# HGRN turns, output products and bias set-up reordered on TensorE in a two-layer decoder step

## What was changed

In a turn, the products of the samples are issued behind the blocks of all four heads. The output products take the two heads of a pair in turn, product by product, where one head's eleven products stood before the other's; their results lie in different halves of the output partitions. The set-up of the compressed branch's bias reads 128 columns of one line of one-hots per product, with four products in the four groups of 32 rows, each to a bank of its own. The rows of the samples are made once over 1032 columns in six products, and VectorE copies the window, the new tokens and the compressed positions out of them. The product for the prompt's bias lines moves from the set-up to the rows, and the wait for the rows' bias moves from in front of tiles 52 to 78 to behind them.

```diff
@@ -309,8 +313,8 @@
 
         place[0] = setup_at
         line_hot = sb([32, 384])
-        pc_hot = sb([32, 16, 2, P])
-        s_hot = sb([P, 2, L_END])
+        pc_line = sb([P, PC_LINE])
+        s_line = sb([P, S_LINE])
         pc_mask = sb([P, 2, 16])
         lines = mixt[0:12].rearrange("p t n -> p (t n)")[:, 0:384]
 
@@ -961,28 +965,29 @@
 
         def pool_setup(pool):
             pool.wait_ge(chunk_done.sem, first["even", 0])
-            for dst, name in ((line_hot, "line_hot"), (pc_hot, "pc_hot"), (s_hot, "s_hot"), (pc_mask, "pc_mask"),
+            for dst, name in ((line_hot, "line_hot"), (pc_line, "pc_line"), (pc_mask, "pc_mask"), (s_line, "s_line"),
                               (s_bias, "s_mask"), (s_biasn, "s_own"), (pc_some, "pc_some"), (pages, "page_table")):
                 pool.dma_start(dst, dram[name]).then_inc(setup_loaded.sem, 16)
 
         def pe_setup(pe):
             setup_loaded.wait(pe, NSETUP)
-            nc.tensor.matmul(ps[0:12, 4, 0:384], relb4[0:32, :], line_hot[:], start=True, stop=True)\
-                .then_inc(toep_done.sem, 1)
-            for n in range(16):
+            pe.wait_ge(tok_ready.sem, 1)
+            for k in range(4):
                 for a in range(2):
-                    c = 24 * n + 12 * a
-                    last = nc.tensor.matmul(ps[:, 6, c:c + 12], pc_hot[:, n, a, :], relb4[0:32, :], start=True, stop=True)
+                    for q in range(4):
+                        r, y, c = slice(32 * q, 32 * q + 32), P * a + 16 * (15 - 4 * q - k), 24 * k + 12 * a
+                        last = nc.tensor.matmul(ps[:, 4 + q, c:c + 12], pc_line[r, y:y + P], relb4[r, :], start=True, stop=True,
+                                                tile_position=(32 * q, 0))
             last.then_inc(toep_done.sem, 1)
 
         def pe_setup_rows(pe):
             rb_ready.wait(pe)
-            pe.wait_ge(toep_copied.sem, 3)
-            pe.wait_ge(tok_ready.sem, 1)
-            for c in range(0, L_END, 512):
-                w = min(512, L_END - c)
+            pe.wait_ge(toep_copied.sem, 2)
+            nc.tensor.matmul(ps[0:12, 7, 0:384], relb4[0:32, :], line_hot[:], start=True, stop=True)
+            for c, w in ((0, 512), (512, 512), (PAST, TS)):
                 for k in range(2):
-                    last = nc.tensor.matmul(ps[0:S_ROWS, 4 + c // 512, 0:w], rb[:, k, :], s_hot[:, k, c:c + w],
+                    y = c + 4 - 4 * k
+                    last = nc.tensor.matmul(ps[0:S_ROWS, 4 + c // 512, 0:w], rb[:, k, :], s_line[:, y:y + w],
                                             start=(k == 0), stop=(k == 1))
             last.then_inc(toep_done.sem, 1)
 
@@ -997,22 +1002,25 @@
         def dve_setup(dve, chain):
             setup_loaded.wait(dve, NSETUP)
             dve.wait_ge(toep_done.sem, 1)
-            nc.vector.tensor_copy(lines, ps[0:12, 4, 0:384]).then_inc(toep_copied.sem, 1)
-            dve.wait_ge(toep_done.sem, 2)
             for a in range(2):
-                src = ps[:, 6, 0:384].rearrange("p (n a h) -> p a h n", a=2, h=12)[:, a]
+                src = ps[:, 4:8, 0:96].rearrange("p q (k a h) -> p a h q k", a=2, h=12)[:, a]
+                mask = pc_mask[:, a, :].rearrange("p (q k) -> p q k", q=4).unsqueeze(1)
                 for at_, heads in BY_HALF:
                     m = len(range(12)[heads])
-                    last = nc.vector.tensor_tensor(pc_bias[:, a, at_:at_ + m, :], src[:, heads, :],
-                                                   pc_mask[:, a, :].unsqueeze(1).broadcast_to([P, m, 16]), ALU.add)
+                    last = nc.vector.tensor_tensor(pc_bias[:, a, at_:at_ + m, :].rearrange("p h (q k) -> p h q k", q=4),
+                                                   src[:, heads], mask.broadcast_to([P, m, 4, 4]), ALU.add)
                 last.then_inc(toep_copied.sem, 1)
 
         def dve_setup_rows(dve, chain):
-            dve.wait_ge(toep_done.sem, 3)
-            whole = s_bias[:, 0:1536].rearrange("p (a n) -> p a n", a=3)
-            chain(nc.vector.tensor_tensor(whole, whole, ps[0:S_ROWS, 4:7, :], ALU.add))
-            chain(nc.vector.tensor_tensor(s_bias[:, 1536:L_END], s_bias[:, 1536:L_END],
-                                          ps[0:S_ROWS, 7, 0:L_END - 1536], ALU.add))
+            dve.wait_ge(toep_done.sem, 2)
+            nc.vector.tensor_copy(lines, ps[0:12, 7, 0:384]).then_inc(toep_copied.sem, 1)
+            old = ps[0:S_ROWS, 4:6, :].rearrange("p a n -> p (a n)")
+            fresh = s_bias[:, L_SN:L_W].rearrange("p (a n) -> p a n", n=TS)
+            chain(nc.vector.tensor_tensor(s_bias[:, L_S:L_SN], s_bias[:, L_S:L_SN], old, ALU.add))
+            chain(nc.vector.tensor_tensor(fresh, fresh, ps[0:S_ROWS, 6, 0:TS].unsqueeze(1).broadcast_to([S_ROWS, 16, TS]),
+                                          ALU.add))
+            chain(nc.vector.tensor_tensor(s_bias[:, L_W:L_C], s_bias[:, L_W:L_C], old[:, PAST - WIN:PAST], ALU.add))
+            chain(nc.vector.tensor_tensor(s_bias[:, L_C:L_C + NCMP_S], s_bias[:, L_C:L_C + NCMP_S], old[:, 31:PAST:16], ALU.add))
             chain.settle()
             nc.vector.tensor_tensor(s_biasn, s_biasn, s_bias[:, L_SN:L_SN + 64].unsqueeze(1).broadcast_to([S_ROWS, NB, 64]),
                                     ALU.add).then_inc(toep_copied.sem, 1)
@@ -1020,7 +1028,7 @@
         def pool_toep(pool):
 
 
-            pool.wait_ge(toep_copied.sem, 1)
+            pool.wait_ge(toep_copied.sem, 3)
             pool.dma_start(line_dram, lines).then_inc(line_stored.sem, 16)
             line_stored.wait(pool)
             pool.dma_start(copies_dram, bass.AP(line_dram.tensor, 0, [[0, P], [1, 12 * 384]])).then_inc(line_stored.sem, 16)
@@ -1306,9 +1314,12 @@
                     for n in range(2):
                         last = nc.tensor.matmul(ps[:, bank, at_ + n * P:at_ + n * P + P], kk[:, n * P:n * P + P],
                                                 qq[:, n * P:n * P + P], start=True, stop=True)
-                    if m <= TS // 2:
-                        last = nc.tensor.matmul(ps[0:64, 6 + i % 2, 64 * (i // 2):64 * (i // 2) + 64], kk[:, TP:TOK], qq[:, TP:TOK],
-                                                start=True, stop=True)
+            for i in range(4) if m <= TS // 2 else ():
+                hh = 4 * g + i
+                c, r = hh // 2, slice(64 * (hh % 2), 64 * (hh % 2) + 64)
+                kk, qq = (kls[l % 2][r, c], qls[l % 2][r, c]) if m else (hk[r, c], proj[r, T_HQ + c])
+                last = nc.tensor.matmul(ps[0:64, 6 + i % 2, 64 * (i // 2):64 * (i // 2) + 64], kk[:, TP:TOK], qq[:, TP:TOK],
+                                        start=True, stop=True)
             last.then_inc(hg_a.sem, 1)
 
         OUT_BANKS, TURNED_BANKS = (6, 7, 2, 3), (0, 1, 6, 7)
@@ -1320,20 +1331,21 @@
                 pe.wait_ge(evac.sem, first["even_v", 0] + 2)
             if c == 2:
                 pe.wait_ge(evac.sem, first["even_v", 0] + 3)
+            o = [ps[64 * g:64 * g + 64, OUT_BANKS[c], :] for g in range(2)]
+            v = [slice(C_HI + HD * hh, C_HI + HD * hh + HD) for hh in (2 * c, 2 * c + 1)]
             for g in range(2):
-                r, hh = slice(64 * g, 64 * g + 64), 2 * c + g
-                v = slice(C_HI + HD * hh, C_HI + HD * hh + HD)
-                o = ps[r, OUT_BANKS[c], :]
-                nc.tensor.matmul(o[:, 0:TP], vtok[:, 0, v], at[:, hh, 0:TP], start=True, stop=False,
+                nc.tensor.matmul(o[g][:, 0:TP], vtok[:, 0, v[g]], at[:, 2 * c + g, 0:TP], start=True, stop=False,
                                  skip_group_check=True)
-                nc.tensor.matmul(o[:, P:TP], vtok[:, 1, v], at[:, hh, TP:TP + P], start=False, stop=False,
+            for g in range(2):
+                nc.tensor.matmul(o[g][:, P:TP], vtok[:, 1, v[g]], at[:, 2 * c + g, TP:TP + P], start=False, stop=False,
                                  skip_group_check=True)
-                nc.tensor.matmul(o[:, TP:TOK], vtok[0:64, 2, v], at[0:64, hh, 384:448], start=False, stop=False,
-                                 skip_group_check=True)
-                for b in range(NB):
-                    last = nc.tensor.matmul(o[:, TP + TS * b:TP + TS * b + TS], s0[:, c, b, :],
-                                            qe[:, g, c, TS * b:TS * b + TS], start=False, stop=(b == NB - 1),
-                                            skip_group_check=True)
+            for b in range(NB):
+                for g in range(2):
+                    nc.tensor.matmul(o[g][:, TP + TS * b:TP + TS * b + TS], s0[:, c, b, :],
+                                     qe[:, g, c, TS * b:TS * b + TS], start=False, stop=False, skip_group_check=True)
+            for g in range(2):
+                last = nc.tensor.matmul(o[g][:, TP:TOK], vtok[0:64, 2, v[g]], at[0:64, 2 * c + g, 384:448], start=False,
+                                        stop=True, skip_group_check=True)
             last.then_inc(hg_o.sem, 1)
 
         def pe_hgrn_turned(pe):
@@ -1396,12 +1408,13 @@
```

(19 more changed lines are left out.)

## The program it belongs to

```python
def mix_even(xn, past, lb, w_in, w_out, hg_norm, qk_norm, ..., rel_bias):
    hq, hf, hi, hgate, nq, kcr, vcr, ksr, vsr, kwr, vwr, ng = split_cols(xn @ w_in, EVEN_WIDTHS)
    log_f = jnp.log(lb + (1.0 - lb) * jax.nn.sigmoid(hf))          # 8 heads of 64
    o_h, s_fin = hgrn2_scan(hq, log_f, hi, s0)                      # gated linear attention, state s0 for samples
    o_h = rms_norm(o_h, hg_norm) * jax.nn.silu(hgate)
    ...
    o_c, o_s = nsa_cmp_sel(q, q_pos, kc, vc, ..., rel_bias)         # softmax attention, T5 bias of 32 buckets
    o_w = window_attn(q, win_all[:, :, 0], win_all[:, :, 1], q_pos, k_pos_win, rel_bias)
    return jnp.concatenate([o_h, o_n], axis=-1) @ w_out, ...
```

## The kernel as it stood

| what | before |
| --- | --- |
| median of three runs | 1805.58 us |
| span of the profiled execution | 1803.4 us |
| PE busy in it | 1697.2 us (94%) |
| DVE, ACT, POOL busy | 1041.4, 551.1, 154.3 us |
| PE's share of the chain that ended last | 82% |
| mean granted TensorE clock | 0.964 of full |
| 295.70 to 303.00 us, right behind the set-up products: clock, time of 16 tile records | 0.61, 7.33 us |
| 338.17 us, between two turns: time of 14 tile records | 3.97 us |
| 352 to 391 us, turns: PE busy, DVE busy, clock | 39.00, 23.76 us, 1.00 |
| 391 to 435 us, turns: PE busy, DVE busy, clock | 44.00, 16.93 us, 0.96 |
| 262.60 to 277.10 us: DMA share, GB/s | 0.99, 276 |
| set-up loads: `s_hot`, `pc_hot` | 1728 KB, 512 KB |

### One profiled run, no edit

How to read it: one execution, slowest core, us unless ns; L and a number is a source line. 1 busy time by engine, 2 the same in 40 slices (tenths; PEclk the granted TensorE clock), 3 DMA queues, 4 the chain that set the end, 5 groups by cost and what they waited for, 6 DMA issues and landing times.

```text
span 1803.4 us, 28500 instructions
## 1 busy us (share of the span) xinstructions
PE 1697.2 (94%) x11584; PEld 1477.4 (82%) x11584; DVE 1041.4 (58%) x1388; ACT 551.1 (31%) x755; POOL 154.3 (9%) x155
## 2 busy tenths in 40 slices
PE   6999998999999988999999999999999757999998
PEld 6999985777887645689999879999977535999996
DVE  6777632554775654267766367776516736777642
ACT  5343321012134723133432233333202313333321
POOL 1000020000021323000000111110100001000020
PEclk9999998999989998999999999999999778999999
DMA  5345355222272417156764246675335251444432
GB/s 186 140 159 198 135 172 169 80 84 75 80 257 71 159 59 265 59 186 244 266 253 178 82 161 239 246 272 205 124 139 219 121 234 71 157 146 155 154 111 76
DMA packets 48814, 287.82 MB, mean 160 GB/s; under 512 B 7492, under 2 KB 18400, under 8 KB 24640
## 3 DMA queue, kind: packets, MB, share of 16 engines
q1 hardware_dynamic: 43184, 236.26, 36.4%
q0 software_dynamic: 5552, 50.46, 7.7%
HBM read 280.51 MB, written 41.62 MB: 179 GB/s over the span
## 4 chain that ended last, share of the span: by engine, by line
PE 82%; DVE 9%; ACT 3%; DMA 3%; issue 2%; POOLq 0%; POOL 0%; SPq 0%; DVEq 0%; ACTq 0%
PE ps L705 16%; PE ps L707 15%; PE ps L706 15%; PE ps L717 6%; PE ps L1383 6%; PE ps L1436 3%; PE ps L2375 2%; DVE w_lo L696 2%; PE ps L1639 2%; ACT w_hi L690 2%; PE ps L1307 2%; DVE mem L684 1%; PE ps L1608 1%; PE ps L2056 1%; PE ps L903 1%
## 5 line engine op out<-in xcount | busy, mean ns | idle before, releaser
L705 PE MATMUL ps<-x_hi,w_hi 128*128 128x320 f32 x1408 | 438.8, 312 | 28.4 <-DVE w_lo L696 22.0
L706 PE MATMUL ps<-x_lo,w_hi 128*128 128x320 f32 x1408 | 437.3, 311 | 0.0
L707 PE MATMUL ps<-x_hi,w_lo 128*128 128x320 f32 x1408 | 437.2, 311 | 0.0
L696 DVE TENSOR_TENSOR w_lo<-live,w_hi 128x2048 fp32r<-128x2048 f32 (+1 forms) x120 | 300.6, 2505 | 180.8 <-ACT w_hi L690 180.8
L690 ACT ACTIVATE w_hi<-mem 128x2048 fp32r<-128x2048 f32 (+1 forms) x120 | 250.3, 2086 | 258.5 <-DVE mem L684 258.5
L705 PEld LDWEIGHTS ps<-x_hi,w_hi 128*128 128x128 f32 x1408 | 266.3, 189 | 33.3 <-DVE w_lo L696 24.9
L707 PEld LDWEIGHTS ps<-x_hi,w_lo 128*128 128x128 f32 x1408 | 266.3, 189 | 0.0
L706 PEld LDWEIGHTS ps<-x_lo,w_hi 128*128 128x128 f32 x1408 | 266.3, 189 | 0.0
L705 PE MATMUL ps<-act_hi,w_hi 128*128 128x320 f32 x704 | 218.9, 311 | 6.3 <-DVE w_lo L696 6.3
L706 PE MATMUL ps<-act_lo,w_hi 128*128 128x320 f32 x704 | 218.3, 310 | 0.0
L707 PE MATMUL ps<-act_hi,w_lo 128*128 128x320 f32 x704 | 218.2, 310 | 0.0
(11 more groups left out here) (376 smaller groups left out, 1899.6 us busy)
## 6 DMA issues: line engine op xcount, KB each, us to landing
live<-in_w_fi SPq DMA_DIRECT2D x88, 1024.0 KB, 4.8
live<-in_w_fo SPq DMA_DIRECT2D x32, 1408.0 KB, 6.1
mem<-in_dil SPq DMA_DIRECT2D x16, 1152.0 KB, 11.0
out_old_dil<-in_old_dil POOLq DMA_DIRECT2D x8, 2032.0 KB, 9.1
live<-in_w_even SPq DMA_DIRECT2D x12, 1024.0 KB, 4.8
live<-in_w_gate SPq DMA_DIRECT2D x8, 1024.0 KB, 4.8
out_old_dil<-in_old_dil POOLq DMA_DIRECT2D x8, 1008.0 KB, 7.7
mem<-in_slc SPq DMA_DIRECT2D x32, 192.0 KB, 4.0
```

The lines of the kernel that those rows point to most:

```text
L696: nc.vector.tensor_tensor(w_lo[:, slot, 0:w], ring[:, slot, 0:w], w_hi[:, slot, 0:w].bitcast(F32), ALU.subtract).then_inc(w_split.sem, 1)
L705: nc.tensor.matmul(out, wh, hi, start=first_k, stop=False)
L706: nc.tensor.matmul(out, wh, lo, start=False, stop=False)
L707: return nc.tensor.matmul(out, wl, hi, start=False, stop=last_k)
```

## Measured

Run time went down by 2.6%.

The changed kernel took 1755.57 us (median of four runs, 1748.20 to 1757.29) where the kernel before took 1803.28 (four runs, 1792.21 to 1811.36). The ratio is 0.9742, with a 95% interval of 0.9708 to 0.9776: 47.7 us faster. The profiled execution spans 1752.9 us, 50.5 less than the profile before.

The account below looks back on a forecast made before the run. The prediction took TensorE to set the pace where the change acts, so its savings shorten the run. The terms summed to about 36 us, discounted to 34, giving 1771 us, between 1756 and 1787 8 times in 10.

Parts of the forecast that it names:

- TensorE sets the pace, and VectorE keeps up: Where the change acts: TensorE always busy in turns, VectorE half or less; VectorE's 5.0 us turn fits a 5.5 period.
- The feared case: TensorE outruns VectorE, idles every turn, clock falls to 0.61; tiles between turns cost about 30 us, ending near 1810 us.
- Turns: Eight turns with samples: 3.56 us each becomes 1.75 with samples behind the blocks, saving about 14.5 us.
- Set-up products: Compressed branch's bias: 32 products, 9.36 us, should need about 2.6 with four row groups at once, saving 6.8.
- Rows of the samples: Set-up: sixteen records, 5.82 us, become about 3.2 with six products instead of eight, saving 2.6.
- The wait for VectorE: TensorE's wait of 2.9 us for VectorE should be covered by 26 tiles.
- the wait for weights: TensorE's wait of 3.6 us for weights shortens with about 1.5 MB fewer bytes, worth about 3 us.
- The low clock: Behind the set-up products: 16 records take 7.33 us, costing 2.8 us; most of it was counted as saved.
- Output products: Alternating halves saves 1.5 of 3.7 us per pair; the last pair hides behind VectorE's gates, so 4.5 us.
- The sum: All forecast savings together: about 36 us, discounted slightly to 34, giving 1771 us.

## Looking back

### Why the prediction was right about the way and too small in size

The forecast was 34 us faster, 1771 us with a range of 1756 to 1787; measured were 47.7 us faster, 1755.57 us, 0.4 us below the low end of the range. The main cause is that TensorE, which sets the pace here, needs 38.2 us less from the kernel's start to the end of the input projection. In the turns it is 15.9 us, as the small products of the heads now overlap without a switch of weight shape between them. Up to the first turn it is 22.3: the set-up products run side by side (7.5), two waits are gone (6.5), the rows of the samples are fewer (2.0), and the clock falls less (6.1). The output products add 5.8. With the old order of the turns alone put back the kernel took 1772.6 us, with the whole old set-up put back 1776.5.

- **TensorE sets the pace, and VectorE keeps up: right.** In the whole stretch of the turns TensorE idled 1.4 us of 94.4 (0.7 for weights, 0.7 behind the last tile). The feared case, idle time in each turn and a clock of 0.61, did not come: the clock there was 1.00. Its price was worked out for 176 tile records, where the kernel has 226 between the first and the last turn. That VectorE is busy for half of the time or less was read too low for the turns without samples (23.76 of 39 us). No row shows the 5.0 us that were put down for its turn; in the changed kernel it waited between 0.37 and 3.88 us for the products of each of the last fourteen turns.
- **Turns, 14.5 us forecast, 15.9 measured.** The sample product does break the overlap, as the forecast said; what it did not say is why. With the samples between the heads but with 128 weight columns (the last 128 tokens' keys in place of the last 64) a turn took 1.81 us and the kernel 1753.4; with 64 columns 3.56 and 1772.6. The switch between 64 x 128 and 64 x 64 weights costs the time; moving the samples behind the blocks leaves one switch in a turn. The forecast's 1.19 and 0.6 make 1.79 a turn and not 1.75; 1.57 was measured.
- **Set-up products, 6.8 forecast, 7.5 measured** (9.36 to 1.90 us). The old products ran at a low clock themselves: 9.36 us at 0.76 in the first profile, 11.42 at 0.61 in a second one of the same kernel. With all of the new ones in one row group they took 10.81 and the kernel 1764.8. The Trainium skill, TensorE: Matmul & The Clock Gate, Measured speedup vs the span model, gives 3.07 times for four row tiles at 512 columns. Here, at 12 columns, it is 115 ns (at a clock of 0.91) against 30 ns a record, 3.9 times.
- **Rows of the samples, 2.6 forecast, 2.0 measured.** Six products took 3.87 us in place of the 3.2 put down for them, where eight had taken 5.82. The product of the prompt's lines (0.74 us) only moved.
- **The wait for VectorE, 2.9, and the wait for weights, about 3: right in size.** Both left the set-up. That fewer bytes did the second is shown only in part: with the samples' line of one-hots padded to the old load's 1728 KB, 1.0 us of the wait came back.
- **The low clock, 2.8 counted, is the mis-sized step.** That term was right (7.33 us of 16 tile records became 4.50), but the low clock showed in three more stretches of the profile before (0.80, 0.90 and 0.76 of full), here in its chain of waits:

```profile
277.17 8.42 PE ps L1383 x24
...
311.74 15.86 PE ps L1383 x52
...
431.21 6.68 PE ps L1383 x18
```

At full clock the 24 records ahead of the set-up products take 6.73 us (in the kernel with the padded line), the 52 behind the wait for VectorE 14.24 and the last 18 behind the turns 5.04 (both in the changed kernel). That is 5.0 us that the sum did not have. These places are not fixed, so a part of the 5.0 is chance: a second profile of the kernel before has 8.42, 15.62 and 5.04 us there and loses 5.1 us behind three other turns with samples instead, and the kernel with the old set-up but the new turns has 6.73, 14.23 and 5.04 and slower set-up products, 11.87 us. In no profile does a tile group between turns lose clock where the samples stand behind the blocks.

- **Output products, 4.5 forecast, 5.8 measured.** A pair went from about 3.8 to 1.94 us, 1.9 saved where 1.5 was put down. Three pairs stand in the chain of waits, 5.6 us; the last one hides behind VectorE's gates, as forecast, and the wait for these grew from 0.9 to 3.5 us. The stretch took 64.1 and 64.0 us in the two profiles with the old order of the outputs and 57.9 to 58.5 in the six with the new one.
- **The sum was 36 and was discounted to 34 without a row that asked for it.** Its terms add up to 37.1 with the whole of the low clock. In the traces the same stretch gave 44.0, 5.0 of the difference by the three stretches of low clock.
- **Beyond the change the traces differ by chance or for reasons left open.** The sample attention gave 11.1 us in this pair of profiles, by its clock (0.86 and 0.98); an unchanged kernel ran it at 0.94 in 89.3 us, and two runs of that kernel side by side took 1790.9 and 1803.4. The compression and the prompt attention gave 3.4 us back. Of the 47.7 us, 3.7 lie outside the stretches that the change touched, and no run tells to what they belong.

### What to carry to other kernels

Here products that use half of the array's rows overlapped as long as they had one weight shape (1.81 us a turn) and lost the overlap at each switch to another (3.56): group products by shape, or pad the narrow one to the others' width, before looking for idle time. When a profile shows tiles slower than their neighbours, look at the granted clock of that stretch and at what ran ahead of it; look for every such stretch, not the one beside the change, and in a second profile too, as the places move. A gain in a long program is read stage by stage, since an unchanged stage took 97.3 us in one profile of this kernel and 89.3 in the next.

### What the runs showed of the hardware that was not expected

- Between products of 128 weight columns a narrower one costs more than one as wide: with 64 columns in place of 128 the same turn took 3.56 us instead of 1.81. Behind the blocks the four narrow products took 0.38 us together.
- The granted clock fell with TensorE busy all the time: to 0.50 in the 32-row products done one behind another, and to 0.69 behind two of eight turns that switch shapes. With four row groups the clock stayed at 1.00 over the 1.90 us that the products then took; whether the rows or the shorter time kept it there is open.
- Behind the gates all kernels with the new set-up ran slower than those with the old one. The first matmul of the compression to that of the prompt attention took 72.9, 73.0 and 73.2 us in the three profiles with the old set-up and 75.7 to 78.8 in the five with the new one. The second six microseconds of it, in the changed kernel and then in the kernel before (busy us of PE, PEld, DVE, ACT and POOL with their instructions, then granted clock, DMA share, GB/s):

```profile
463.90:469.90 6.00, 6.00 (x30) 5.04 (x29) 4.57 (x7) 1.42 (x3) 2.69 (x5) 0.66 1.03 367
```

```profile
507.90:513.90 6.00, 6.00 (x38) 5.04 (x37) 5.60 (x9) 1.44 (x3) 2.32 (x5) 0.86 1.05 382
```

The granted clock is 0.66 in the first and 0.86 in the second. The longer wait for the gates is not the whole reason: the kernel with the old set-up and the new turns and outputs has it too, 3.5 us, and keeps its 73.0. What in the new set-up brings the lower clock here was not settled.
